# An encoder layer: attention epilogue read from PSUM, first modulation on TensorE, angle products earlier, x loaded in pieces, and GpSimd's scaling and gating on VectorE

**Profile.** The page is one execution under the profiler, slowest core; times in us unless marked ns, Lnnn a source line. Parts: engine busy times, 40 slices in busy tenths (PEclk is TensorE's granted clock), DMA queues, the critical chain, the costliest instruction groups (busy, mean ns, idle before and its releaser), DMA issues.

```text
span 1781.1 us, 28771 instructions; the slowest of 8 cores (1767.8 to 1781.1 us)
## 1 busy us (share of the span) xinstructions
PE 1629.7 (91%) x10072; PEld 813.4 (46%) x10072; DVE 790.5 (44%) x1452; ACT 641.4 (36%) x973; POOL 282.2 (16%) x358
## 2 busy tenths in 40 slices
PE   0399999999999899999998768998999999999999
PEld 0244444444444355555555544443444444444444
DVE  2544433344455676655656675345532222222211
ACT  1432211222133667777666653213612221211100
POOL 0000101001000450110345543101110010000100
PEclk9999999999999999999999889999999999999999
DMA  9946859766837110000101123826354453833633
GB/s 252 237 108 145 164 136 186 174 146 155 167 75 145 24 33 6 1 2 2 26 2 20 22 34 63 175 45 151 54 85 85 80 89 69 162 71 71 113 68 92
DMA packets 60971, 166.28 MB, mean 93 GB/s; under 512 B 6560, under 2 KB 10784, under 8 KB 60832
## 3 DMA queue, kind: packets, MB, share of 16 engines
q0 software_dynamic: 34416, 92.32, 31.8%
q1 hardware_dynamic: 24240, 67.91, 11.9%
q10 hardware_dynamic: 2176, 4.19, 1.0%
HBM read 239.94 MB, written 16.78 MB: 144 GB/s over the span
## 4 chain that ended last, share of the span: by engine, by line
PE 79%; DVE 6%; issue 6%; DMA 5%; ACT 2%; POOL 1%; ACTq 1%; DVEq 0%; POOLq 0%; SPq 0%
PE pp L563 17%; PE pp L535 16%; PE pp L539 16%; PE pp L843 8%; PE pp L1080 5%; PE pp L1547 5%; PE pp L1051 3%; PE pp L1592 3%; DMA arena<-xT 2%; PE pp L1561 1%; PE pp L1570 1%; PE pp L932 1%; PE pp L335 1%; DMA arena<-w_ada 1%; DVE arena L466 1%
## 5 line engine op out<-in xcount | busy, mean ns | idle before, releaser
L535 PE MATMUL pp<-arena 128*128 128x512 bf16 x1408 | 337.2, 381 | 10.0 <-ACT arena L476 4.8
L539 PE MATMUL pp<-arena 128*128 128x512 bf16 x1408 | 336.2, 382 | 0.0
L563 PE MATMUL pp<-arena 128*128 128x512 bf16 x1408 | 305.0, 379 | 0.0
L632 DVE TENSOR_TENSOR arena<-arena,pp 128x512 bf16<-128x512 f32 x176 | 120.7, 687 | 404.2 <-PE pp L539 391.5
L1061 ACT ACTIVATE arena<-pp 128x1024 bf16<-128x1024 f32 x256 | 251.1, 1024 | 70.7 <-PE pp L1051 69.5
L590 ACT ACTIVATE arena<-pp 128x512 f32<-128x512 f32 x176 | 105.0, 597 | 475.8 <-PE pp L535 475.7
L535 PEld LDWEIGHTS pp<-arena 128*128 128x128 bf16 x1408 | 137.7, 98 | 179.2 <-issue 17.1
L539 PEld LDWEIGHTS pp<-arena 128*128 128x128 bf16 x1408 | 138.8, 99 | 169.3 <-issue 6.0
L563 PEld LDWEIGHTS pp<-arena 128*128 128x128 bf16 x1408 | 137.7, 98 | 167.6 <-issue 2.9
L843 PE MATMUL pp<-arena 128*128 128x512 bf16 (+1 forms) x896 | 183.1, 353 | 10.0 <-ACT arena L861 7.9
L1080 PE MATMUL pp<-arena 128*128 128x129 bf16 x2048 | 165.8, 226 | 0.6 <-DVE arena L1087 0.6
(11 more groups left out here) (139 smaller groups left out, 1334.2 us busy)
## 6 DMA issues: line engine op xcount, KB each, us to landing
arena<-w_ada SPq DMA_DIRECT2D x72, 512.0 KB, 8.9
arena<-f1w POOLq DMA_DIRECT2D x44, 512.0 KB, 10.5
arena<-f2w POOLq DMA_DIRECT2D x44, 512.0 KB, 7.2
x_kept<-arena SPq DMA_DIRECT2D x32, 256.0 KB, 6.8
arena<-x_kept SPq DMA_DIRECT2D x16, 512.0 KB, 14.3
outT<-arena SPq DMA_DIRECT2D x16, 512.0 KB, 4.9
arena<-f1w POOLq DMA_DIRECT2D x16, 384.0 KB, 13.0
arena<-f2w POOLq DMA_DIRECT2D x16, 384.0 KB, 11.6
```

Source lines behind the costliest of these rows:

```text
L535: mm = pe.matmul(ps(2 * q), lhsT=W1s[n][j % 3][:, k, fl * 128:(fl + 1) * 128], rhs=HTG[n][half][:, k, :], start=(k == 0), stop=(k == NCH - 1))
L539: mm = pe.matmul(ps(2 * q + 1), lhsT=W3s[n][j % 3][:, k, fl * 128:(fl + 1) * 128], rhs=HTG[n][half][:, k, :], start=(k == 0), stop=(k == N ...
L563: mm = pe.matmul(ps(4 + half), lhsT=W2s[n][j % 2][:, f, dl * 128:(dl + 1) * 128], rhs=GT[n][:, f, half * 512:(half + 1) * 512], start=(f = ...
L632: dve.tensor_tensor(out=GT[n][:, f, half * 512:(half + 1) * 512], in0=SL[n][q], in1=ps(2 * q + 1), op=ALU.mult).then_inc(GLU.sem, GLU.up(( ...
```

**Old kernel.**

| what | value |
|---|---|
| time, median of 3 runs | 1785.73 us (1784.14 to 1789.12) |
| time of the profiled execution | 1782.61 us |
| its span, slowest core | 1781.1 us (cores: 1767.8 to 1781.1) |
| mean granted TensorE clock of the cores | 0.980 to 0.985 |
| PE busy | 1629.7 us (91%) |
| DVE busy | 790.5 us (44%) |
| ACT busy | 641.4 us (36%) |
| POOL busy | 282.2 us (16%) |

**Reference program.**

```python
def reference(x, c, positions, w_ada, b_ada, ...):      # x (8, 2048, 1024) f32, one layer
    mod = (jax.nn.silu(c) @ w_ada[l] + b_ada[l]).reshape(b, 9, 1, 1024)
    sh1, sc1, g1, sh2, sc2, g2, sh3, sc3, g3 = [mod[:, i] for i in range(9)]
    h = rmsnorm(x, norm_ffn1) * (1.0 + sc1) + sh1
    x = x + 0.5 * g1 * swiglu(h, ffn1_w1, ffn1_w3, ffn1_w2)            # 1024 -> 2816 -> 1024
    h = rmsnorm(x, norm_mix) * (1.0 + sc2) + sh2
    x = x + g2 * token_mixing(h, ...)
    h = rmsnorm(x, norm_ffn2) * (1.0 + sc3) + sh3
    return x + 0.5 * g3 * swiglu(h, ffn2_w1, ffn2_w3, ffn2_w2)

def token_mixing(h, ...):
    # differential attention, 4 heads, 2 maps of 64, v of 128
    w = softmax(q0 k0 / 8) - lam * softmax(q1 k1 / 8)
    oa = rmsnorm(w @ v, da_subln) * (1.0 - lam_init)
    # retention in chunks of 128, 4 heads, forward and backward
    y_f = retention_chunkwise(qr, kr, vr, lg_f)   # (qr kr * decay) vr + (qr * xi) @ state
    y = rmsnorm(y_f + y_b, ret_norm) * silu(ret_gate)
    merged = sigmoid(merge_a + b0) * (oa @ w_branch_a) + sigmoid(merge_r + b1) * (y @ w_branch_r)
    return merged @ w_out
```

**Change tried.** At the start, TensorE multiplies w_ada by the vector directly (fp32, one column) instead of VectorE summing the eight pieces; the normed first half of x is written in place into the room of the second half, half of its modulations run on VectorE, and the second half of x is loaded piece by piece once its room is free. The squares for the next norm start at up step 12 instead of 4. The angle products run in the first steps of the down phase, and the sine tables at its step 6 instead of in the mixer. The reloads of x before the merge are spread over its steps. The attention epilogue no longer copies the accumulator to SBUF and scales both maps; it copies one map and combines the other from PSUM, leaving the common factor to the norm, and the gain goes to the copy after the transpose. In the retention, the scaling of q and the multiply by the gate move from GpSimd to VectorE, the copy of y from ScalarE to VectorE, and its square from GpSimd to ScalarE. The order of VectorE's fills changes with them.

```diff
@@ prologue
         for c in range(NCH):
+            for g in range(2):
+                mod_wait(sp, g, c)
             sp.dma_start(out=X1[:, 2:4, c, :], in_=x_v[:, c, 1024:2048].rearrange("p (g s) -> p g s", g=2)).then_inc(
                 XL[1][c].sem, XL[1][c].up('in', 16))
+    def mod_wait(eng, g, c):
+        s = HTV if c % 2 else HTD
+        eng.wait_ge(s.sem, s.at((0, g, c)))
+    def pe_ada_direct(pe, g, k):
+        if g == 0 and k == 0:
+            pe.wait_ge(SIC.sem, SIC.at('silu'))
+        pe.wait_ge(WAL[g][k].sem, WAL[g][k].at('in'))
+        for j in range(8):
+            mm = pe.matmul(ada_ps(g)[:, j:j + 1], lhsT=ADP[g * NCH + k][:, j * 128:(j + 1) * 128], rhs=SC[:, k:k + 1],
+                           start=(k == 0 and j == 0), stop=(k == NCH - 1), skip_group_check=True)
+        if k == NCH - 1:
+            mm.then_inc(ADA.sem, ADA.up(g))
@@ dve_normed, act_modulate
+        if n == 0 and g < 2:
+            dve.tensor_tensor(out=X1[:, 2 + g, c, :], in0=xblk(n, g, c), in1=FRS[0][g], op=ALU.mult).then_inc(
+                NMU.sem, NMU.up((n, g, c)))
+            return
+    def dve_modulate_first(dve, g, c):
+        dve.wait_ge(NMU.sem, NMU.at((0, g, c)))
+        dve.tensor_scalar(out=HTG[0][g][:, c, :], in0=X1[:, 2 + g, c, :], scalar1=NA[:, c:c + 1], scalar2=MOD[:, c:c + 1],
+                          op0=ALU.mult, op1=ALU.add).then_inc(HTV.sem, HTV.up((0, g, c)))
@@ pe_ffn
             for g in range(2):
-                pe_square_sum(pe, n, g)
-            pe_ada(pe, 0)
-            pe_ada(pe, 1)
+                for k in range(NCH):
+                    pe_ada_direct(pe, g, k)
+                    if g == 1 and k < 2:
+                        pe_square_sum(pe, n, k)
@@ act_ffn, dve_ffn
             for g in range(2):
-                for c in range(NCH):
+                for c in range(0, NCH, 2):
                     act_modulate(act, n, g, c)
+            m0 = 12 if n == 0 and tg == 0 else 4
...
                         act_square(act, 'm', 2 + half, d)
+                        if i == 6:
+                            act_tables(act)
...
             for g in range(2):
-                for c in range(NCH):
-                    dve_ada_term(dve, g, c)
-                    if c:
-                        dve_square_add(dve, n, g, c)
-            dve_mod(dve, 0)
-            dve_mod(dve, 1)
+                for c in range(1, NCH):
+                    dve_square_add(dve, n, g, c)
             for g in range(2):
                 for c in range(NCH):
                     dve_normed(dve, n, g, c)
+                dve_mod(dve, g)
+            dve.wait_ge(MODS.sem, MODS.at(('na', n)))
+            for g in range(2):
+                for c in range(1, NCH, 2):
+                    dve_modulate_first(dve, g, c)
@@ attention epilogue
-    def dve_epi_copy(dve, P):
-        dve.wait_ge(PVM.sem, PVM.at(8 * P + 7))
-        dve.tensor_copy(out=ACS, in_=pp[2][:, :].rearrange("p (q c) -> p q c", q=2)[:, :, 0:260]).then_inc(
-            EVA.sem, EVA.up(P))
+    def dve_epi(dve, P):
...
+        dve.wait_ge(PVM.sem, PVM.at(8 * P + 7))
+        acc = pp[2][:, :].rearrange("p (q c) -> p q c", q=2)
+        dve.reciprocal(out=RCP, in_=acc[:, :, 258]).then_inc(EPD.sem, EPD.up((P, 'rc')))
+        dve.tensor_copy(out=AC0[:, :, 0:129], in_=acc[:, :, 0:129]).then_inc(EPD.sem, EPD.up((P, 'a0')))
+        dve.wait_ge(EPD.sem, EPD.at((P, 'a0')))
+        dve.scalar_tensor_tensor(out=RL, in0=AC0[:, :, 128], scalar=NLAM[:, 0:1], in1=RCP, op0=ALU.mult,
+                                 op1=ALU.mult).then_inc(EPD.sem, EPD.up((P, 'rl')))
         dve.wait_ge(EPD.sem, EPD.at((P, 'rl')))
         for qt in range(2):
-            dve.tensor_scalar(out=T1E[:, qt, :], in0=ACS[:, qt, 130:258], scalar1=RL[:, qt:qt + 1], scalar2=None,
-                              op0=ALU.mult).then_inc(EPD.sem, EPD.up((P, 't1', qt)))
+            o = dve.scalar_tensor_tensor(out=OE[:, qt, :], in0=ps(4 + qt, 130, 258), scalar=RL[:, qt:qt + 1],
+                                         in1=AC0[:, qt, 0:128], op0=ALU.mult, op1=ALU.add)
+        o.then_inc(EVA.sem, EVA.up(P))
@@ retention
-    def pool_qx(pool, p):
+    def dve_qx(dve, p):
...
-            pool.tensor_tensor(
+            dve.tensor_tensor(
                 out=QX[:, ci], in0=RT[:, 0:2, n * 128:(n + 1) * 128].unsqueeze(2).broadcast_to([128, 2, 2, 128]),
                 in1=XI, op=ALU.mult).then_inc(QXP.sem, QXP.up((p, ci)))
-        act.copy(out=YC.rearrange("p (x h) v -> p h x v", h=2),
-                 in_=pp[3][:, :].rearrange("p (h x v) -> p h x v", h=2, x=4)).then_inc(B67.sem, B67.up(p))
+        dve.tensor_copy(out=YC.rearrange("p (x h) v -> p h x v", h=2),
+                        in_=pp[3][:, :].rearrange("p (h x v) -> p h x v", h=2, x=4)).then_inc(B67.sem, B67.up(p))
-        pool.tensor_tensor(out=YSQ, in0=YC, in1=YC, op=ALU.mult).then_inc(YSP.sem, YSP.up(p))
+        act.activation(out=YSQ, in_=YC, func=AF.Square).then_inc(YSP.sem, YSP.up(p))
-        pool.tensor_tensor(out=flat, in0=flat, in1=gate, op=ALU.mult).then_inc(YGP.sem, YGP.up(p))
+        dve.tensor_tensor(out=flat, in0=flat, in1=gate, op=ALU.mult).then_inc(YGP.sem, YGP.up(p))
@@ dve_fill, P >= 24 (P == 32 too for what belongs to P - 1)
+            if kp == 1 and p > 8:
+                if p > 9:
+                    y_copy(dve, p - 2)
+                epi_copy(dve, P - 2)
+            if kp == 2 and p < 16:
+                dve_qx(dve, p)
+            if kp == 3 and p > 8:
+                dve_y_sum(dve, p - 1)
+            if kp == 3:
                 if p < 16:
-                    dve_mask(dve, p)
+                    dve_state(dve, p - 1, kv_bank(p - 1))
+                dve_epi_square(dve, P - 1)
+            if kp == 5 and p < 16:
+                dve_mask(dve, p)
+            if kp == 6:
                 dve_epi_out(dve, P - 1)
-            if kp == 6 and p > 8:
-                dve_y_gate(dve, p - 1)
+                if p > 8:
+                    dve_y_times_gate(dve, p - 1)
+                    dve_y_gate(dve, p - 1)
+            if kp == 7 and p < 16:
+                dve_y_out(dve, p)
@@ sp_back
-            sp.wait_ge(SPL[g].sem, SPL[g].at('out'))
-            for c in range(0, NCH, 2):
+                sp.wait_ge(MMC.sem, MMC.at((hf, k // 2 + 1, MORDER[hf][1])))
+                sp.wait_ge(SPL[g].sem, SPL[g].at('out'))
                 sp.dma_start(out=X2[:, g, c:c + 2], in_=x1_d[g * 128:(g + 1) * 128, c * 512:(c + 2) * 512].rearrange(
```

More of the change, by code:

```diff
@@ L172, in write_program @@
     ADP += [view(156 * K + i * 4 * K, F32, [1024]) for i in range(5)]
-    ACCA = [view(194 * K + i * 4 * K, F32, [1024]) for i in range(2)]
+    ACCA = view(194 * K, F32, [1024])
     ADS = [view(198 * K + i * 4 * K, F32, [1024]) for i in range(2)]
@@ L305, in dve_ada_term @@
     def dve_ada_term(dve, g, k):
[L306 to L313, removed]
+        i = g * NCH + k
+        src, acc = ADS[i % 2], ACCA
+        dve.wait_ge(WSTL[i % 2].sem, WSTL[i % 2].at((g, k)))
         if k == 0:
[L315 to L318, removed]
+            dve.wait_ge(ADA.sem, ADA.at(0 if g == 2 else g - 1))
             dve.tensor_scalar(out=acc, in0=src, scalar1=SC[:, 0:1], scalar2=None, op0=ALU.mult).then_inc(
@@ L475, in act_modulate @@
         dst = HT[g][:, c, :] if n == 'm' else HTG[n][g % 2][:, c, :]
-        act.activation(out=dst, in_=FTM[scr(n)][c % 2], func=AF.Identity, scale=NA[:, k * 8 + c:k * 8 + c + 1],
+        src = X1[:, 2 + g, c, :] if n == 0 and g < 2 else FTM[scr(n)][c % 2]
+        act.activation(out=dst, in_=src, func=AF.Identity, scale=NA[:, k * 8 + c:k * 8 + c + 1],
                        bias=MOD[:, 3 * k * 8 + c:3 * k * 8 + c + 1]).then_inc(HTD.sem, HTD.up((n, g, c)))
+    def dve_modulate_first(dve, g, c):
+        dve.wait_ge(NMU.sem, NMU.at((0, g, c)))
+        dve.tensor_scalar(out=HTG[0][g][:, c, :], in0=X1[:, 2 + g, c, :], scalar1=NA[:, c:c + 1], scalar2=MOD[:, c:c + 1],
+                          op0=ALU.mult, op1=ALU.add).then_inc(HTV.sem, HTV.up((0, g, c)))
     def pool_ffn(pool, n):
@@ L532, in pe_ffn @@
                 for k in range(NCH):
-                    if m < 2:
+                    if m < 2 and n == 0 and tg == 0:
+                        mod_wait(pe, half, k)
+                    elif m < 2:
                         pe.wait_ge(HTD.sem, HTD.at((n, tg * 2 + half, k)))
@@ L575, in act_ffn @@
                 act_rs(act, n, g)
+            act.activation(out=LTMP[:, 6:7], in_=CT[:, 0:1], func=AF.Silu).then_inc(SIC.sem, SIC.up('again'))
             act.wait_ge(MODS.sem, MODS.at(('na', n)))
             for g in range(2):
-                for c in range(NCH):
+                for c in range(0, NCH, 2):
                     act_modulate(act, n, g, c)
@@ L590, in act_ffn @@
                 act.activation(out=SL[n][q], in_=ps(2 * q), func=AF.Silu).then_inc(SIL.sem, SIL.up((n, tg, f, half)))
-                if extra and 4 <= m < 36 and m % 2 == 0:
```

(84 more changed lines are left out.)

79 lines of the change are left out of this document (28 added, 51 removed).

**Estimate beforehand.** The prediction took TensorE to bound the kernel, so gains come from its waits: 20 (last attention groups) + 2 (start) + 4 (sine tables) + 3 (merge) = 29 us, from 1785.7 to 1757 us, between 1738 and 1774.

**Effect.** Change in run time: -1.2%.

The changed kernel takes 1764.79 us (median of 4 runs, 1760.33 to 1768.14), against 1785.81 us before: ratio 0.9878, 95% interval 0.9852 to 0.9905, that is 21 us less. In some executions, of either kernel, the cores of one die run slower; the comparisons leave these out. The slowest core's span fell from 1781.1 to 1763.0 us, and the mean granted clock of the cores rose to between 0.988 and 0.992.

What follows compares the result with a forecast made beforehand.

Steps and rivals of the forecast that it cites:

- The last eight attention groups: End of the attention loop: VectorE, unhindered by GpSimd, updates the state sooner; 20 us of TensorE's 27.7 us wait taken back.
- The limit: In the last eight attention groups, VectorE's own load, about 13 us a group, becomes what bounds them.
- The start: Start of the kernel: direct fp32 modulation matmuls, shorter modulation and second half of x queued ahead of weights; 2 us gained.
- The last piece: At the start, the second half of x, queued ahead of the next modulation weights, takes back most of some 10 us.
- The case for "slower": Slow start costs 25 us and VectorE gives only 15 us back in the attention loop; about 1796 us, chance of slower 0.05.
- VectorE stands behind the queued x: One of two reasons for a 25 us loss at the start: VectorE is held up by the queued x.
- the late end of the fp32 matmuls: The other reason for a 25 us loss at the start: the fp32 matmuls of the direct modulation end late.
- The sine tables: Start of the mixer: with the tables moved away, TensorE's 7.9 us wait for ScalarE shrinks; 4 us gained.
- The merge: Spread reloads of x may help the merge's weights, for which TensorE waited 5.9 us; 3 us gained.

**Why the prediction was right in sum and wrong at the start.**

The forecast was 29 us less, 1757 us, with a range of 1738 to 1774; 21 us less came out, at 1764.8 us. The direction and the range held. The kernel is faster because GpSimd, quiet in the last eight of the 32 attention groups, no longer slows VectorE there: these groups fell from 122.4 to 96.2 us. It is not faster still because the new start lost 20.1 us. Term by term (medians of the cores):

- **The last eight attention groups: forecast 20 us, measured 26.2 (122.4 to 96.2 us). This is the main cause of the gain.** The reason given was that GpSimd's passes slow VectorE, which then lets TensorE wait for the retention state. The slowing is shown. With GpSimd passes added to the changed kernel that nobody in the loop waits for, these groups took 20.7 us more, and the whole kernel 0.9989 of before (0.9976 to 1.0002); VectorE was busy 104 us instead of 86 for the same instructions, and TensorE waited 8.0 us for the state update again instead of 1.4. With the scaling of q and the gate back on GpSimd they took 13.6 us more, though VectorE had less to do; there TensorE waited for VectorE's read of the attention accumulator instead, 14.3 us against 6.1. With the old epilogue alone they took 2.2 us more, so the shorter epilogue is not what pays. The scaling of 128 columns, 1246 ns before, on which the forecast rested, took 283 ns in that run, where GpSimd was quiet. The Trainium skill says in "SBUF — State Buffer", section "Who interferes with whom", that a VectorE instruction with two inputs in SBUF contends with a GpSimd instruction that reads SBUF. The added passes agree in part: the scaling of q, which has two such inputs, went from 683 to 1272 ns, and a two-element operation of that kind from 221 to 749 ns, but the multiply by the gate, which has two as well, stayed at 1216 ns (1220 without the passes).
- The limit was named rightly and sized closely: VectorE, at about 13 us a group. In the changed kernel the chain runs through VectorE from group to group in 12.3 us (its copy of the transposed output starts at 1001.7 and at 1014.1 us), and it is busy 86 of the 96 us. The work it took over is 3.8 us a group (two scalings of 683 ns, a gate of 1220, a copy of 1225), and the forecast said about 5.
- What the forecast left out of these groups is the clock. It took back waits alone, 20 us of the 27.7. On the slowest cores TensorE's idle time fell by 14.75 us, since other waits came where 26.3 us for the state update went. Its busy time fell by another 11.75 us for the same matmuls, at a granted clock of 0.85 before, with spells at 1.2 GHz, and 1.00 in the changed kernel. With the GpSimd passes added the clock was 0.88 again. So 20 lies near 26 partly by luck: the waits came out smaller than forecast, and the clock, which had no term, gave the rest. No run brought back the waits without the lower clock.
- **The start: forecast 2 us gained, measured 20.1 us lost. This is the step that failed.** The forecast named 20 us of fp32 matmuls behind the square sums (20.28 us measured, in place of 6.6 before), some 10 us back from a shorter modulation, and the second half of x queued ahead of the next weights, which takes most of that again. These terms do not add up to a gain of 2 us, and nothing was put down for VectorE being spared the sums of w_ada. With VectorE spared them the square sums ended 6.3 us earlier (65.7 instead of 72.0 us), and the shorter modulation gave about 6 us, so that up to the second gate product of the feed-forward layer all cancelled, 96.0 us before and 96.9 after. The last piece was mis-sized: I took it as most of 10 us, and it is a wait of 20 on top. VectorE works in order, its term of the next modulation stands between two gate products, and it stood still for 21.2 us, with TensorE behind it for 16.6. With the first two of these weight pieces issued ahead of x, and nothing else altered, the kernel took 1743.2 us (0.978 of before, 0.9765 to 0.9796), and the third gate product came at 99.4 instead of 120.1 us. With the whole old start it took about 1741 us (0.9772, 0.9747 to 0.9796). So the change as made keeps half of what its other parts earn, and nothing in the new start is a gain even with the weights first. The loss is not the same everywhere: in the four other runs that kept the new start the third gate product came at 115.3 to 117.4 us, 15 to 17 later than before. The case for "slower" in the forecast named a loss of 25 us at the start, with two reasons, and took it for unlikely; it came at 20. Its reason that VectorE stands behind the queued x held; the late end of the fp32 matmuls, at 86 us, did not matter, as it was the same with the weights first. The Trainium skill says in "DMA: Bandwidth & Descriptors", section "Two DMAs through the same engine are not ordered", that within one queue of one DMA engine descriptors start in order, which is all that is needed here. The trace agrees: the weight piece was issued at 97.7 us, 2.8 us behind the last of x, which landed at 108.3 us, and it landed 20.3 us after its issue, at 118.0.
- **The sine tables: forecast 4 us, measured 5.4** in the mixer's tiles (89.9 to 84.5 us); TensorE's wait of 7.9 us for ScalarE there is gone. Against it, the down phase of the first layer's second half takes 1.5 us longer (76.9 to 78.4 us), with a new wait of 1.3 us for VectorE's residual, where the angle products now stand. The traces alone carry this; no run undid it, but the changed kernel and its six variants all have 83.8 to 84.5 us and 78.4 us there.
- **The merge: forecast 3 us, measured 6.6** (152.4 to 145.8 us; by each core's own length 6.1). The reason given holds for part: with the old reloads of x put back the stretch took 148.2 us and TensorE waited 4.0 us for the weights w_br again on the slowest core, so they are worth about 2.4 us. The traces offer two sources for the other 4 us: that wait was longer still before, 4.5 us on the mean of the cores against 2.7 with the old reloads back, and TensorE's busy time in the stretch fell by 1.5 us, with the clock (0.91 granted from 1210 to 1250 us of before, around the wait of 5.9 us, and 1.00 in the changed kernel). This was not tested.
- Groups 0 to 23 gained 3.2 us, which the forecast had at nothing. With the old epilogue alone they took 2.6 us more, so most of that is the epilogue's.

The sum came close by luck, because errors stood against each other: the start was taken 22 us too good, and the attention groups, the merge and the tables together some 14 us too small (6.2, 3.2, 3.6 and 1.4 us). Another 3.6 us were lost in the rest of the first feed-forward layer and not foreseen: the traces show 1.5 for the longer down phase and 2.7 for the lower clock behind the wait of the start, and since kernels with the same code there differ by 4 us, they allow no finer account. (The forecast also says that x arrives after 42.3 us; that is the length of its wait in the chain, and x landed at 54.7 us. The sum does not use it.) What stays open is why the multiply by the gate was not slowed, what a wait costs without the clock falling behind it, and 4 us of the merge.

**What to carry to other kernels.**

Where GpSimd and VectorE both stream from SBUF and VectorE is on the path, a pass moved to VectorE can cost less than it frees, even if VectorE then looks full: compare the mean time of the same form of instruction beside a busy and beside a quiet GpSimd before counting the work. When loads are made later, follow the queue behind them: look which engine, working in order, needs the next transfer of that queue, and put that transfer first. Price each wait against what the engines do in order, and not against time gained elsewhere in the same stage.

**What the runs showed of the hardware.**

- A VectorE operation on two elements took 1101 ns beside GpSimd passes of 1195 and 2125 ns, and 221 ns without them; squares of 128 columns took 832 and 286 ns, and a scaling of 128 columns 1246 and 283 ns. The size of the operation did not protect it. A multiply of 1024 columns took 1216 ns with the added passes and 1220 ns without, so not every operation was hit.
- GpSimd passes that nothing in the attention loop waited for cost its last eight groups 20.7 us, with 46.4 us of GpSimd time, and moved the granted clock of TensorE from 1.00 to 0.88 there: an engine that TensorE did not wait for in these groups reached it through VectorE.
- A wait of TensorE of 16.6 us at the start was followed by a granted clock of 0.57 from 119.0 to 125.8 us, and the sixteen matmuls behind it took 6.2 us, the next sixteen 3.5 us.
- 96 passes of fp32 matmuls of one column took 20.28 us, 211 ns each. Over the 256 of the new start TensorE was busy 54.7 us with matmuls and, beside them, 55.2 us with their weight loads.
